# Full-precision query tiles, statistics from x by columns, and a new order of the first units in a hybrid decoder layer

## The chip, the cores and the metric

The kernel runs on all 8 NeuronCores of one Trainium2 chip. Every core gets the same stream of weights and works for 64 of the 512 tokens. The metric is the device time of the slowest core, in microseconds (us); three runs of the kernel before gave 319.27, 319.89 and 320.54, median 319.89. Engines: TensorE (PE; PEld is its weight load), VectorE (DVE), ScalarE (ACT), GpSimd (POOL), and SyncE (SP), which here issues the loads.

## What is computed

```python
def reference(x, mem, g_mix, w_in, ...):              # x 512 x 1024, mem 256 x 1024, float32
    h = x + hybrid_mixer(rmsnorm(x, g_mix), w_in, b_forget, g_fox, g_moba, w_out)
    h = h + memory_cross_attention(rmsnorm(h, g_cross), rmsnorm(mem, g_mem), w_q_mem, w_kv_mem, w_o_mem)
    h = h + conv_glu_ffn(rmsnorm(h, g_ffn), w_up, conv_w, conv_b, w_down)
    return rmsnorm(h, g_final)

def hybrid_mixer(a, w_in, ...):
    q_f, k_f, v_f, f_logit, q_m, k_m, v_m = split(a @ w_in)      # 8 heads of 64 in each group
    c = cumsum(log_sigmoid(f_logit + b_forget))                   # over the tokens, per head
    o_f = softmax(q_f k_f / 8 + c[t] - c[s], causal) @ v_f        # group 0: forgetting attention
    o_m = softmax(q_m k_m / 8 - slope * (t - s), causal) @ v_m    # group 1: 2 blocks, top 3: all past keys
    return concat(rmsnorm(o_f, g_fox), rmsnorm(o_m, g_moba)) @ w_out
```

The change lies in the mixer: the statistics of x, the forget logits, and the projections to keys and queries.

## The kernel before

**Stream and ring.** All weights, and x, come as one stream of entries of 128 x 1024 float32 (512 KB): `("xT", i)`, x by columns (transposed), two k tiles of 128 features by 512 tokens each; `("xs", i)`, x by rows, 128 tokens each; `("w", c)`, weight chunk c. `RING` (from `ring_order`, L93) is their order, `SLOT` and `BEFORE` (L146) say which buffer each takes and which entry must be done with it first. SP issues the loads in ring order (L616), waiting for `BEFORE`; the token rows of the core (`own`), the same transposed (`own_t` into `xot`, 64 tokens and 2 carried ones, "TOK" 66) and the constants (`cst`) are issued between. Group g's chunks start at `W_IN * g`: `KQ_ORDER` (L66) gives four key chunks (K) and four query chunks (Q), then four value chunks (w8 to w11 in group 0).

**Two ways to multiply.** A chunk in `DIRECT` is used in full precision (fp32) from where it landed. Any other is cut into a high and a low part in the fast format fp32r: ScalarE rounds it (`round_w`, L555), VectorE subtracts (`cut_w`, L561), and `mm3` (L1523) makes three matmuls (L1525 to L1527) where one would stand. x is cut in the same way (`round_xt` L755, `cut_xt` L1099), multiplied by its gain.

**The opening, TensorE.** 16 matmuls on zeros (L1661); for each of 8 k tiles two matmuls of the forget logits (`wf`, cut, L1666 and L1667) and the three of key unit K00; then K01, K02; RX, which turns the 1/rms of all tokens into a row (`turn_r`); the queries of group 0 (`t_chunk`, L1558, all 66 tokens by 512 columns, fp32); K03; then value unit V00 (`("V", 0, 0, 0)`, its first half needs w8, its second w9); QT, the turned queries; V01, V02; S0, the first scores (`scores`, L1599 on), which adds the forget sums c; then values, scores and attention products in turn. `PE_STEPS` holds this order from K01 on, `EW_STEPS` the one that **both** ScalarE and VectorE go through; each skips the steps in which it has no part, and otherwise takes them strictly in order. Both lists are written out in `first_steps` (L213).

**The opening, ScalarE and VectorE.** Mean squares of x come from `xs` by rows (`square_rows`, L775, with a sum along the row); `inv_rms` (L563) makes 1/rms by Newton steps; RX copies the turned row to `r_row` (L831). Then, in `EW_STEPS` of group 0: K and KL (a key unit is scaled by `r_row` on VectorE, L1141, rounded on ScalarE, L855, cut on VectorE, L1130); `("W", c)`, the cut of chunk c; C0 (VectorE: logits added up and scaled, L1206 to L1211), C1 (ScalarE: Abs, Exp, Ln of the logits, L839 to L843), C2 (VectorE: difference and running sum, L1216 and L1218), C3 (the sum cut: ScalarE L847, VectorE L1221); QS (VectorE: the queries scaled, L1237) on which TensorE's QT waits; QT (the turned queries cut). The order is RX, K00, K01, KL00, KL01, w7 (the fourth key chunk), K02, w8, KL02, w9, C0, QS, C1, K03, KL03, V00, C2, QT, C3, V01, w10, w11, V02, S0. POOL makes the masks as soon as the constants are in (L675 to L692).

**Group 1** has the same units; of its query chunks 0 and 1 are cut, 2 and 3 are direct. `own_rows` (L1818), in the feed-forward part, already multiplies 64 tokens by two 256-column halves into partitions 0 to 63 and 64 to 127 of one bank (L1825).

Of the kernel before, what the change touches and what calls it, by code (L numbers as in the profile page):

```python
# [65 lines left out]
KQ_ORDER = [[("K", 0), ("K", 1), ("K", 2)] + [("Q", j) for j in range(KT // 2)] + [("K", 3)],  # L66
# [16 lines left out]
DIRECT = {kq_chunk("Q", 0, j) for j in range(KT // 2)} | {kq_chunk("Q", 1, j) for j in (2, 3)} | \  # L83
# [50 lines left out]
FIRST_OF = {kind: e for e, (kind, _) in OPENING.items()}  # L134

# [8 lines left out]
def ring_slots():  # L144
# [4 lines left out]
    for r, e in enumerate(RING):  # L149
        for s in range(n, n + OPENING.get(e, ("", 0))[1]):  # L150
            free[s], n = -1, s + 1
        s = min(free, key=lambda s: (free[s], s)) if r >= RPOS[("w", MEMV0)] else r % RAW
# [5 lines left out]
        if SLOT_KIND[s] == "T":  # L158
# [54 lines left out]
def first_steps():  # L213
# [7 lines left out]
    seen = RPOS[("w", 2)]  # L221
# [37 lines left out]
    def group(g, tail):  # L259
        c0 = W_IN * g  # L260
        S, T, Y = (lambda t: ("S", 5 * g + t)), (lambda t: ("T", 5 * g + t)), (lambda p: ("Y", NPAIR * g + p))
        if g == 0:
            pe.extend([("K", 0, 1), ("K", 0, 2), ("RX",)] + [("Q", 0, j) for j in range(KT // 2)])
            ew.extend([("RX",), ("K", 0, 0), ("K", 0, 1), ("KL", 0, 0), ("KL", 0, 1)])
            cut_chunk(kq_chunk("K", 0, 3))
            ew.append(("K", 0, 2))
            cut_chunk(W_IN - 4)
            ew.append(("KL", 0, 2))
            cut_chunk(W_IN - 3)
            ew.extend([("C0",), ("QS", 0), ("C1",)])  # L270
            unit(("K", 0, 3))
        else:
# [10 lines left out]
            pe.extend([("Q", g, j) for j in range(KT // 2)])  # L283
# [13 lines left out]
        for n in range(2 * NT - 1):  # L297
# [9 lines left out]
            if (g, n) == (0, 2):  # L307
                ew.append(("XO",))
# [20 lines left out]
def hymba_layer(nc, stream, own, own_t, small, const, g_final, out):  # L329
    with ExitStack() as ctx:  # L330
# [20 lines left out]
        xot = sb("xot", [P, KT, TOK])  # L351
        a1_h, a1_l = sb("a1_h", [P, KT, TOK], F32R), sb("a1_l", [P, KT, TOK], F32R)
# [23 lines left out]
        with ExitStack() as early:  # L376
            wf = early.enter_context(nc.sbuf_tensor("wf", [P, KT, ZLOW + NH], F32R))
# [10 lines left out]
        r_q = sb("r_q", [P, 1])  # L388
        r_x = sb("r_x", [P, 1])
# [78 lines left out]
        zeroed, sel_ready, wf_hi, wf_lo = sem("zeroed"), sem("sel_ready"), sem("wf_hi"), sem("wf_lo")  # L468
        xo_scaled, xo_hi, xo_lo = sem("xo_scaled"), sem("xo_hi"), sem("xo_lo")
# [1536 lines left out]
```

## Time and profile before

| | |
|---|---|
| runs, slowest core | 319.27, 319.89, 320.54 us |
| span of the profiled execution, core 7 (no other time of it is given) | 318.8 us |
| spans of the eight cores | 315.1 to 318.8 us |
| busy: TensorE, VectorE, ScalarE, POOL | 303.1, 197.2, 168.5, 34.1 us |
| read from memory | 75.72 MB, 238 GB/s over the span |

The page gives busy time by engine and by line; the timeline gives each instruction with its start, and in brackets how long its engine had been idle before it and what ended that. A matmul of full precision appears as two instructions. Starts of successive matmuls, not their lengths, give their pace, as they are pipelined.

### The profile page before, as it was taken

The page shows a single profiled execution, that of the slowest core. Times are in us where ns is not written, and L with a number is a line of the kernel's source. Part 1 is how long each engine was busy: PE and PEld are TensorE (multiplying, and loading weights), DVE is VectorE, ACT ScalarE, POOL GpSimd, SP SyncE. Part 2 cuts the span into 40 slices and gives each one's busy share as a digit, 9 for nine tenths or more (in the row PEclk, how much of TensorE's full clock was granted, in tenths as well). Part 3 has the DMA queues.
Part 4 walks back from the last instruction along what each step waited for, and adds up shares of the span by engine and source line. Part 5 has one row for each costly group of instructions (what it writes and reads, how often), then busy time and mean ns, then how long its engine had stood idle before and what let it go on. Part 6 is the DMA issues. An engine that isn't in the chain of part 4 may idle for free.

```text
span 318.8 us, 5275 instructions; the slowest of 8 cores (315.1 to 318.8 us)
## 1 busy us (share of the span) xinstructions
PE 303.1 (95%) x1995; PEld 228.7 (72%) x1995; DVE 197.2 (62%) x398; ACT 168.5 (53%) x306; POOL 34.1 (11%) x53
## 2 busy tenths in 40 slices
PE   7699999999999999999999999999889999999981
PEld 6377388998877689999996685997446666566640
DVE  2544877845477747456779679876847776652025
ACT  3567356536543325245448664766649868742012
POOL 3003950010010103302300000000000000000000
PEclk9999999999999999999999999999999999999998
DMA  6999993532533290039995998999999999999931
GB/s 125 295 314 334 331 323 122 143 122 68 197 132 132 83 314 3 0 105 273 322 360 204 261 341 276 290 325 311 311 352 319 349 320 324 328 330 340 341 122 34
DMA packets 21574, 76.33 MB, mean 239 GB/s; under 512 B 2411, under 2 KB 2539, under 8 KB 21549
## 3 DMA queue, kind: packets, MB, share of 16 engines
q1 hardware_dynamic: 21469, 75.73, 73.6%
q8 instruction: 16, 0.26, 0.3%
q0 software_dynamic: 80, 0.26, 0.3%
q14 instruction: 9, 0.07, 0.1%
HBM read 75.72 MB, written 0.26 MB: 238 GB/s over the span
## 4 chain that ended last, share of the span: by engine, by line
PE 77%; DMA 12%; DVE 6%; ACT 2%; SPq 1%; issue 1%; ACTq 0%
PE bank L1525 20%; PE bank L1527 19%; PE bank L1526 19%; DMA more<-stream 6%; PE bank L1825 6%; PE bank L1558 5%; DMA h<-own 4%; PE bank L1569 3%; DMA raw<-stream 2%; DVE w_l L561 2%; PE bank L1631 2%; PE bank L1894 1%; PE bank L1599 1%; PE bank L1600 1%; ACT y_f L913 1%
## 5 line engine op out<-in xcount | busy, mean ns | idle before, releaser
L561 DVE TENSOR_TENSOR w_l<-raw,w_h 128x1024 fp32r<-128x1024 f32 x37 | 45.2, 1231 | 12.7 <-ACT w_h L555 12.7
L555 ACT ACTIVATE w_h<-raw 128x1024 fp32r<-128x1024 f32 x37 | 38.4, 1050 | 6.3 <-PE bank L1527 5.4
L1525 PE MATMUL bank<-w_h,a_l 128*66 128x512 f32 x94 | 38.7, 412 | 1.4 <-DVE a_l L1317 1.2
L1527 PE MATMUL bank<-w_h,a_h 128*66 128x512 f32 x94 | 37.0, 393 | 0.0
L1526 PE MATMUL bank<-w_l,a_h 128*66 128x512 f32 x94 | 37.0, 393 | 0.0
L1525 PE MATMUL bank<-w_h,x_l 128*128 128x256 f32 x128 | 36.8, 287 | 0.0
L1527 PE MATMUL bank<-w_h,x_h 128*128 128x256 f32 x128 | 35.9, 281 | 0.0
L1526 PE MATMUL bank<-w_l,x_h 128*128 128x256 f32 x128 | 35.9, 280 | 0.0
L561 DVE TENSOR_TENSOR w_l<-more,w_h 128x1024 fp32r<-128x1024 f32 x24 | 29.0, 1217 | 3.7 <-ACT w_h L555 3.7
L1525 PE MATMUL bank<-x_h,w_l 128*128 128x512 f32 x64 | 25.9, 404 | 0.0
L555 ACT ACTIVATE w_h<-more 128x1024 fp32r<-128x1024 f32 x24 | 24.8, 1051 | 1.9 <-PE bank L1527 1.9
L1527 PE MATMUL bank<-x_h,w_h 128*128 128x512 f32 x64 | 25.3, 395 | 0.0
L1526 PE MATMUL bank<-x_l,w_h 128*128 128x512 f32 x64 | 25.2, 394 | 0.0
L1525 PEld LDWEIGHTS bank<-w_h,x_l 128*128 128x128 f32 x128 | 24.1, 189 | 0.8 <-issue 0.3
L1526 PEld LDWEIGHTS bank<-w_l,x_h 128*128 128x128 f32 x128 | 24.1, 188 | 0.6 <-issue 0.2
L1527 PEld LDWEIGHTS bank<-w_h,x_h 128*128 128x128 f32 x128 | 24.1, 188 | 0.0
L1525 PEld LDWEIGHTS bank<-w_h,a_l 128*66 128x66 f32 x94 | 12.9, 137 | 10.9 <-DVE a_l L1317 2.2
L1527 PEld LDWEIGHTS bank<-w_h,a_h 128*66 128x66 f32 x94 | 12.8, 136 | 8.9
L1526 PEld LDWEIGHTS bank<-w_l,a_h 128*66 128x66 f32 x94 | 12.9, 137 | 8.0 <-issue 0.9
L1525 PE MATMUL bank<-m_h,w_l 128*128 128x256 f32 x64 | 18.4, 288 | 0.0
L1525 PE MATMUL bank<-w_h,m_l 128*128 128x256 f32 x64 | 18.3, 285 | 0.0
L797 ACT ACTIVATE pr<-lg,minima 128x512 f32<-128x512 f32 (+1 forms) x10 | 7.3, 726 | 20.8 <-DVE minima L1167 20.8
(256 smaller groups left out, 656.3 us busy)
## 6 DMA issues: line engine op xcount, KB each, us to landing
raw<-stream SPq DMA_DIRECT2D x57, 512.0 KB, 9.5
more<-stream SPq DMA_DIRECT2D x47, 512.0 KB, 11.8
more_f<-stream SPq DMA_DIRECT2D x12, 512.0 KB, 13.1
more_m<-stream SPq DMA_DIRECT2D x10, 512.0 KB, 16.4
more_t<-stream SPq DMA_DIRECT2D x4, 512.0 KB, 7.8
k_s<-stream SPq DMA_DIRECT2D x4, 512.0 KB, 11.0
raw<-stream SPq DMA_DIRECT2D x6, 256.0 KB, 7.3
lg<-stream SPq DMA_DIRECT2D x3, 512.0 KB, 18.5
```

Source lines behind the costliest of these rows:

```text
L555: nc.scalar.activation(cut_slot(c)[0], entry(r), ACT.Copy).then_inc(rounded, 1)
L561: nc.vector.tensor_tensor(o_l, entry(r), o_h.bitcast(F32), ALU.subtract).then_inc(split, 1)
L797: nc.scalar.activation(pr[0:rows, t % 2, :], lg[0:rows, t % 2, :], ACT.Exp, scale=-1.0, bias=minima[0:rows, t:t + 1], accum_out=sums[0:row ...
L913: ins = nc.scalar.activation(o[:, k, :], b[:, e * TOK:(e + 1) * TOK], ACT.Copy, scale=col(gain + k))
L1525: nc.tensor.matmul(o, sl, mh, start=start, stop=False)
L1526: nc.tensor.matmul(o, sh, ml, start=False, stop=False)
L1527: return nc.tensor.matmul(o, sh, mh, start=False, stop=stop)
L1558: last = nc.tensor.matmul(o, a_f[:, k, :], w[:, j, :], start=k == first, stop=k == end - 1)
L1569: return nc.tensor.transpose(o, src, ident[0:rows, 0:rows])
L1599: nc.tensor.matmul(both, carried_of(qc, j), k_l[:, j, :], start=first, stop=False)
L1631: last = nc.tensor.matmul(YB[hh * HD:(hh + 1) * HD, 0:TOK], v_f[:, k, p * P + hh * HD:p * P + (hh + 1) * HD], pt[:, n % 2, k, hh * TOK:(hh ...
L1825: ins = nc.tensor.matmul(o[a * OWN:(a + 1) * OWN, 0:256], own(k), w[:, j, a * 256:(a + 1) * 256], start=k == first, stop=k == last_k)
```

## The change

- x by rows is not loaded. ScalarE squares the four `xT` entries as they stand (`square_x`), VectorE adds them up (`add_square`, and the two halves of the sum), and four matmuls with a column of ones inside K02 give the sums per token (`x_summed`). The 1/rms turn (`turn_r`) is inside K03.
- The forget logits are made in full precision from `xT` and the gained `wf`: 8 matmuls with 8 columns of weights, to four strips of 32 partitions (`forget_logits`); C0 adds the four up.
- The first six entries, xT and w0, w1, take slots that open late in the kernel (`EARLY`), so the first 14 entries wait for no slot. w1 comes ahead of the last two `xT`; w0 and w1 are cut in halves, and K00 and K01 are interleaved (`first_keys`). The warm-up is 10 matmuls instead of 16.
- All four key units come ahead of the queries, K03 into a bank of its own.
- The queries of both groups are direct: 64 own tokens by two 256-column halves side by side, then the 2 carried tokens by four 128-column quarters (`queries`). QS scales them with one operation and four small ones; QT turns three 128 x 128 blocks. The cut of `xot` (XO) goes.
- The order of `EW_STEPS` in group 0 becomes RX, K00, K01, KL00, KL01, C0, K02, C1, w8, KL02, K03, w9, C2, KL03, C3, QS, V00, QT, V01, w10, w11, V02, S0.

The core of the diff (the logits' and queries' functions and all that the text speaks of):

```diff
--- before.py
+++ after.py
-KQ_ORDER = [[("K", 0), ("K", 1), ("K", 2)] + [("Q", j) for j in range(KT // 2)] + [("K", 3)],
+KQ_ORDER = [[("K", p) for p in range(NPAIR)] + [("Q", j) for j in range(KT // 2)],
...
-DIRECT = {kq_chunk("Q", 0, j) for j in range(KT // 2)} | {kq_chunk("Q", 1, j) for j in (2, 3)} | \
+DIRECT = {kq_chunk("Q", 0, j) for j in range(KT // 2)} | {kq_chunk("Q", 1, j) for j in range(KT // 2)} | \
...
+    order = [("xT", 0), ("w", 0), ("xT", 1), ("w", 1), ("xT", 2), ("xT", 3), ("w", 2), ("w", 3)]
+    for c in range(4, NW):
...
+EARLY = [M0, V0, M0 + 1, V0 + 1, M0 + 2, M0 + 3]
...
-            pe.extend([("K", 0, 1), ("K", 0, 2), ("RX",)] + [("Q", 0, j) for j in range(KT // 2)])
-            ew.extend([("RX",), ("K", 0, 0), ("K", 0, 1), ("KL", 0, 0), ("KL", 0, 1)])
-            cut_chunk(kq_chunk("K", 0, 3))
-            ew.append(("K", 0, 2))
+            pe.extend([("K", 0, 2), ("K", 0, 3)] + [("Q", 0)])
+            ew.extend([("RX",), ("K", 0, 0), ("K", 0, 1), ("KL", 0, 0), ("KL", 0, 1), ("C0",), ("K", 0, 2), ("C1",)])
             cut_chunk(W_IN - 4)
-            ew.append(("KL", 0, 2))
+            ew.extend([("KL", 0, 2), ("K", 0, 3)])
             cut_chunk(W_IN - 3)
-            ew.extend([("C0",), ("QS", 0), ("C1",)])
-            unit(("K", 0, 3))
+            ew.extend([("C2",), ("KL", 0, 3), ("C3",), ("QS", 0)])
...
         unit(("V", g, 0, 0))
-        if g == 0:
-            ew.append(("C2",))
         unit(("QT", g))
-        if g == 0:
-            ew.append(("C3",))
...
         def _(act):
             for i in range(4):
                 round_xt(i)
-            round_w(act, 1)
-            square_rows("xs", 0)
-            square_rows("xs", 1)
+            square_x(0)
+            square_x(1)
             round_w(act, 2)
-            square_rows("xs", 2)
+            square_x(2)
+            square_x(3)
...
+            round_w(act, 3)
...
+            act.wait_ge(x_summed, 1)
+            act.wait_ge(z_done, 2)
+            for q, part_ in enumerate((fz[1], fz[2], s_low[0:NH, :])):
+                nc.scalar.activation(part_, YB[32 * (q + 1):32 * (q + 1) + NH, :], ACT.Copy).then_inc(z_low, 1)
...
                 elif kind == "RX":
+                    act.wait_ge(rq_ready, 1)
+                    nc.scalar.activation(r_q[OWN:2 * OWN, :], r_q[0:OWN, :], ACT.Copy)
+                    for q in range(NPAIR):
+                        last = nc.scalar.activation(r_qc[32 * q:32 * q + CARRY, :], rinv(S_X, NT, TOK)[OWN:TOK, :],
+                                                    ACT.Copy, scale=-HD ** -0.5)
+                    last.then_inc(rq_copied, 1)
                     act.wait_ge(r_turned, 1)
...
         def _(dve):
+            add_square(1)
             cut_w(dve, 2)
+            add_square(2)
+            add_square(3)
+            dve.wait_ge(x_added, 3)
+            nc.vector.tensor_tensor(pr[:, 0, :], pr[:, 0, :], pr[:, 1, :], ALU.add).then_inc(x_added, 1)
+            cut_w(dve, 3)
+            dve.wait_ge(x_summed, 1)
...
                 elif kind == "C0":
                     nc.vector.tensor_tensor(fz[3], YB[0:NH, :], fz[1], ALU.add).then_inc(f_dve, 1)
+                    for n, part_ in enumerate((fz[2], s_low[0:NH, :])):
...
+                        nc.vector.tensor_tensor(fz[3], fz[3], part_, ALU.add).then_inc(f_dve, 1)
...
                 elif kind == "QS":
-                    nc.vector.tensor_scalar(q_tok[0:TOK, :], SC[1][0:TOK, :], r_q[0:TOK, :], None, ALU.mult)\
-                      .then_inc(q_ready, 1)
+                    nc.vector.tensor_scalar(q_tok[:, 0:256], SC[1][:, 0:256], r_q[:, :], None, ALU.mult)
+                    for q in range(NPAIR):
+                        rows = slice(32 * q, 32 * q + CARRY)
+                        last = nc.vector.tensor_scalar(q_tok[rows, 256:384], SC[1][rows, 256:384], r_qc[rows, :], None,
+                                                       ALU.mult)
...
         def _(pe):
+                    if (c, k) == (NPAIR - 2, 3):
+                        pe.wait_ge(x_added, 4)
+                        for i in range(NT):
+                            last = nc.tensor.matmul(PT[1][:, i:i + 1], pr[:, 0, i * P:(i + 1) * P], ones_col,
+                                                    start=True, stop=True)
+                        last.then_inc(x_summed, 1)
+                    if (c, k) == (NPAIR - 1, 2):
+                        turn_r(NT, 1)
...
+            def queries(g):
...
+                for j in range(KT // 2):
+                    chunk_ready(pe, kq_chunk("Q", g, j))
+                    w = entry(RPOS[("w", kq_chunk("Q", g, j))])
+                    for e in range(2):
+                        k = 2 * j + e
+                        for a in range(2):
+                            nc.tensor.matmul(SC[1][a * OWN:(a + 1) * OWN, 0:256], xot[:, k, 0:OWN],
+                                             w[:, 512 * e + 256 * a:512 * e + 256 * (a + 1)], start=k == 0, stop=k == KT - 1)
+                for j in range(KT // 2):
...
+                        for q in range(NPAIR):
+                            last = nc.tensor.matmul(SC[1][32 * q:32 * q + CARRY, 256:384], xot[:, k, OWN:TOK],
+                                                    w[:, 512 * e + P * q:512 * e + P * (q + 1)], start=k == 0, stop=k == KT - 1)
+                    last.then_inc(used, 1)
...
-            for _ in range(16):
+            for _ in range(10):
                 nc.tensor.matmul(PJ[1][:, :], c_hl[:, 0:P], c_hl[:, :], start=True, stop=True)
...
+            def forget_logits(n):
+                for q in range(4):
+                    k = 4 * n + q
+                    last = nc.tensor.matmul(YB[32 * q:32 * q + NH, :], wf[:, k, :],
+                                            entry(RPOS[("xT", k // 2)])[:, (k % 2) * SEQ:(k % 2 + 1) * SEQ],
+                                            start=n == 0, stop=n == 1)
+                last.then_inc(z_done, 1)
...
+            for k in range(3):
+                first_keys(0, k)
+            for k in range(3):
+                first_keys(1, k)
+            for k in range(3, KT):
+                first_keys(0, k)
+                if k % 4 == 3:
+                    forget_logits(k // 4)
+                first_keys(1, k)
```

In `k_tile` the two inserted pieces stand after the three matmuls of tile k.

## Rows read from the trace of the kernel before

**Rows 1.** Cores: span from first to last instruction, mean granted clock.

```profile
core 0: 315.1 us, clock 0.993
...
core 7: 318.8 us, clock 0.996
```

**Rows 2.** Stretches, core 7: start:end, length, busy us per engine, clock, DMA share, GB/s.

```profile
56.00:64.00 8.00, 8.00 (x61) 7.36 (x60) 6.91 (x13) 4.69 (x7) 0.00 (x0) 1.00 0.54 155
240.00:280.00 40.00, 40.00 (x260) 24.38 (x258) 29.52 (x54) 32.15 (x57) 0.00 (x0) 1.00 1.01 329
```

**Rows 3.** Timeline, TensorE, core 0: start us, us, engine, line, operation.

```profile
51.60 0.41 PE L1599 MATMUL bank<-k_l,qc 128*48 128x512 f32 x1 [0.39 <-issue]
```

**Rows 4.** Timeline, TensorE, core 7.

```profile
1.61 5.92 PE L1661 MATMUL bank<-c_hl 128*128 128x512 f32 x16 [1.61 <-POOL c_hl L668]
...
10.42 0.43 PE L1666 MATMUL bank<-x_l,wf 128*40 128x512 f32 x1 [1.73 <-DVE x_l L1099]
...
36.20 3.60 PE L1558 MATMUL bank<-more,xot 128*66 128x512 f32 x8
...
45.23 0.28 PE L1525 MATMUL bank<-w_h,x_l 128*128 128x256 f32 x1
...
48.08 0.41 PE L1569 MATMUL bank<-cst,q_tok 66*128 66x66 f32 x4
...
54.65 0.40 PE L1599 MATMUL bank<-k_l,qc 128*48 128x512 f32 x1 [0.39 <-issue]
```

**Rows 5.** Timeline, VectorE, core 7.

```profile
28.22 0.17 DVE L577 TENSOR_SCALAR ms<-ss 128x5 f32<-128x5 f32 x1 [4.24 <-ACT raw L775]
...
33.49 1.29 DVE L1141 TENSOR_TENSOR k_s<-bank,r_row 128x512 f32<-128x512 f32 x2 [0.83 <-ACT r_row L831]
34.88 3.13 DVE L1130 TENSOR_TENSOR k_l<-k_s,k_h 128x512 fp32r<-128x512 f32 x2
...
41.40 1.23 DVE L561 TENSOR_TENSOR w_l<-raw,w_h 128x1024 fp32r<-128x1024 f32 x1 [1.65 <-ACT w_h L555]
...
45.40 0.68 DVE L1209 TENSOR_TENSOR pr<-pr,r_row 8x512 f32<-8x512 f32 x1
46.12 0.47 DVE L1211 TENSOR_SCALAR pr<-pr,vec 8x512 f32<-8x512 f32 x1
46.52 0.73 DVE L1237 TENSOR_SCALAR q_tok<-bank,r_q 66x512 f32<-66x512 f32 x1
...
51.71 1.21 DVE L1218 TENSOR_TENSOR_SCAN pr<-y_f,pr 8x512 f32<-8x512 f32 x1
...
53.87 0.68 DVE L1221 TENSOR_TENSOR c_hl<-pr,c_hl 8x512 fp32r<-8x512 f32 x1
```

**Rows 6.** Timeline, ScalarE, core 7.

```profile
13.70 1.34 ACT L755 ACTIVATE x_h<-raw,vec 128x512 fp32r<-128x512 f32 x2 [1.13 <-DMA raw<-stream]
15.43 1.34 ACT L755 ACTIVATE x_h<-raw,vec 128x512 fp32r<-128x512 f32 x2 [0.40 <-DMA raw<-stream]
...
32.79 0.60 ACT L831 ACTIVATE r_row<-bank 128x512 f32<-128x512 f32 x1 [2.12 <-PE bank L1569]
...
40.32 1.99 ACT L555 ACTIVATE w_h<-raw 128x1024 fp32r<-128x1024 f32 x2
46.12 0.72 ACT L839 ACTIVATE lg<-pr,vec 8x512 f32<-8x512 f32 x1 [3.81 <-DVE pr L1209]
...
48.81 0.63 ACT L843 ACTIVATE lg<-lg 8x512 f32<-8x512 f32 x1
```

**Rows 7.** Chain that ended last, core 7: start us, us, what.

```profile
239.37 3.60 PE bank L1825 x32
...
243.60 0.24 PE bank L1526
```

**Rows 8.** Stretches at the end, core 0.

```profile
308.00:310.00 2.00, 0.00 (x0) 0.00 (x0) 1.80 (x11) 0.63 (x4) 0.00 (x0) 1.00 0.02 4
310.00:311.00 1.00, 0.00 (x0) 0.00 (x0) 0.82 (x6) 0.08 (x1) 0.00 (x0) 0.80 0.00 0
```

More of the change, by code:

```diff
@@ L151, in ring_slots @@
             free[s], n = -1, s + 1
-        s = min(free, key=lambda s: (free[s], s)) if r >= RPOS[("w", MEMV0)] else r % RAW
+        if r < len(EARLY):
+            s = EARLY[r]
+        elif r < RPOS[("w", MEMV0)]:
+            s = (r - len(EARLY)) % RAW
+        else:
+            s = min(free, key=lambda s: (free[s], s))
         before.append(last.get(s))
@@ L282, in group @@
             ew.append(("MS",))
-            pe.extend([("Q", g, j) for j in range(KT // 2)])
+            pe.append(("Q", g))
             cut_after(c0 + 4)
@@ L351, in hymba_layer @@
         xot = sb("xot", [P, KT, TOK])
+        with ExitStack() as early:
+            y_sq = early.enter_context(nc.sbuf_tensor("y_sq", [P, TOK], F32))[:, :]
+            y_acc = early.enter_context(nc.sbuf_tensor("y_acc", [P, 2, TOK], F32))
         a1_h, a1_l = sb("a1_h", [P, KT, TOK], F32R), sb("a1_l", [P, KT, TOK], F32R)
@@ L664, in _ @@
         def _(pool):
[L666 removed]
+            for t in (c_hl, q_h, q_l, qc):
                 v = t[:, :, :].rearrange("p a b -> p (a b)") if len(t.shape) == 3 else t[:, :]
@@ L1646, in unit @@
                     pe.wait_ge(q_ready, s[1] + 1)
-                    for p in range(NPAIR):
-                        last = turn(o[:, p * TOK:(p + 1) * TOK], q_tok[0:TOK, p * P:(p + 1) * P], TOK)
+                    for p in range(3):
+                        last = turn(o[:, p * P:(p + 1) * P], q_tok[:, p * P:(p + 1) * P], P)
                 elif s[0] == "V":
@@ L1656, in unit, with first_keys @@
                     last.then_inc(pj_done, 1)
-            pe.wait_ge(zeroed, 2)
-            for _ in range(16):
+            pe.wait_ge(zeroed, 1)
+            for _ in range(10):
                 nc.tensor.matmul(PJ[1][:, :], c_hl[:, 0:P], c_hl[:, :], start=True, stop=True)
-            pe.wait_ge(wf_lo, 1)
-            wh, wl = w_view(0, "F")
-            for k in range(KT):
+            def forget_logits(n):
+                pe.wait_ge(wf_gained, 1)
+                for q in range(4):
[4 more added lines that the diff above has]
+                last.then_inc(z_done, 1)
+            def first_keys(c, k):
+                wh, wl = w_view(c, "F")
+                o, half = PJ[c][:, :], k // (KT // 2)
+                pe.wait_ge(rounded, max(X_PIECE[k], W_PIECE[c][half]))
+                nc.tensor.matmul(o, wh[:, k, :], x_h[:, k, :], start=k == 0, stop=False)
                 pe.wait_ge(split, X_PIECE[k])
-                nc.tensor.matmul(YB[0:ZLOW + NH, :], wf[:, k, :], x_l[:, k, :], start=k == 0, stop=False)
-                last = nc.tensor.matmul(YB[0:ZLOW + NH, :], wf[:, k, :], x_h[:, k, :], start=False, stop=k == KT - 1)
+                nc.tensor.matmul(o, wh[:, k, :], x_l[:, k, :], start=False, stop=False)
+                pe.wait_ge(split, W_PIECE[c][half])
+                last = nc.tensor.matmul(o, wl[:, k, :], x_h[:, k, :], start=False, stop=k == KT - 1)
                 if k == KT - 1:
-                    last.then_inc(z_done, 1)
-                if k in (0, KT // 2):
-                    pe.wait_ge(split, W0_PIECE[k // (KT // 2)])
-                last = mm3(PJ[0][:, :], wh[:, k, :], wl[:, k, :], x_h[:, k, :], x_l[:, k, :], k == 0, k == KT - 1)
-            last.then_inc(used, 1)
+                    last.then_inc(used, 1)
+            for k in range(3):
[7 more added lines that the diff above has]
+                first_keys(1, k)
             for s in PE_STEPS:
```

196 lines of the change are left out of this document (104 added, 92 removed).

## Prediction

> **What bounds the kernel now.** I read the page first; then the cores, of which 7 is the slowest with a span of 318.8 us, 3.7 us behind core 0 [rows 1]; then the busy time by stretch; then the timelines of TensorE, ScalarE and VectorE over the first 60 us. The stretches split the span in two. From 56 us on TensorE hardly stops: 8.00 of 8 us at 56 to 64, 40.00 of 40 at 240 to 280, where the stream's DMA share is 1.01 as well [rows 2]. So a delay at 56 us finds no idle stretch later that would swallow it. The cores bear this out by themselves: the first scores matmul (L1599, which I call S0) starts at 51.60 us on core 0 and at 54.65 on core 7 [rows 3, 4], 3.05 us apart, and the spans are 3.7 us apart [rows 1]. The change is therefore worth what it does to the start of S0, plus what it does to the second group's queries.
>
> What releases S0 at 54.65? Not TensorE. S0 needs the low half of the forget sums (step C3), which VectorE ends at 53.87 + 0.68 = 54.55 [rows 5]. Ahead of that stands one chain of small steps that VectorE and ScalarE hand to each other, and it begins where the row of 1/rms is copied out (step RX, L831: 32.79 + 0.60 = 33.39) [rows 6]. From there to the end of C3 are 21.2 us. TensorE lives beside it: queries until 39.8, the fourth key unit, V00 at 45.23, the turned queries (QT) at 48.08, V01, V02, then S0 [rows 4]. It is neither early nor late.
>
> **The change, up to the row of 1/rms.** Gone are four loads of x by rows (2.1 MB; worth nothing by themselves, as nothing on the chain waits for the stream once x is in), their four squares, and 16 matmuls of the forget logits (0.23 to 0.24 us each in the chain, like all cut ones of 512 columns [rows 7], 3.7 us). The squares come from x by columns: four squares on ScalarE (1.0 us each, by L555 of the same size [rows 6]), three full sums and a half on VectorE (1.2 each, 0.65), four one-column matmuls inside the third key unit. x itself lands later, since chunk w1 is now ahead of it: its pairs came 1.73 us apart (13.70 and 15.43 [rows 6]), so the last lands near 17 instead of 15.4, is cut by 19, and the two key units interleaved with it end at 16.7 + 8 x 0.70 + the second four logit matmuls. Those are full precision, 8 columns of weights by 512, four in four column strips. Ends: one after the other they cost 0.88 each (four took 3.5 us, L1558 [rows 4]), 3.5 per four; less than 0.88 per four is not possible, as each strip streams all 512 columns. The nearest row has two strips at once: 32 half-width instructions in 3.60 us where one at a time gives some 7 [rows 7]. I take 1.1 per four, near the lower end, since the two strips of that row cost little more than one. TensorEngine Tiling of the Trainium skill (Performance Considerations) gives up to 32 weight columns a tiling factor of 4; no row here shows four strips, and by the page alone a four would cost 0.88 and the sum below be 0.4 us less.
>
> So the first two units end near 23.4 (before: 25.5). The third reaches its fourth k at 26.2. ScalarE gets through two squares, w2, two squares by 23.4; VectorE's sums end at 26.0 and its cut of w3 at 27.2, or 29.0 if POOL's mask work, now moved here by the earlier constants, holds it as it held the two L1130 cuts (3.13 us for what is 1.3 otherwise [rows 5]). 1/rms started at 28.22 and its row was out at 33.39, 5.2 us later [rows 5, 6]; five tiny copies are added on ScalarE in front of that copy, partly beside the turn, 0.3. So the row is out at 32.9 to 34.5. I take 33.6: **no gain here**, though TensorE then holds all four key units by 36.4 and the queries by 42 (3.60 + carried 2.3), where it was 45.2.
>
> **The change, from the row to S0.** This is where I expect the result. The two engines work through one list in order, and the list changes. T is the end of the row's copy. VectorE: two key scalings to T+1.4 (1.29 [rows 5]); two cuts to 2.8; C0, now five operations instead of three (four at 0.71 start to start, by 45.40 and 46.12, one at 0.42 [rows 5]), to 6.1; third key scaled, 6.75. ScalarE: its high half, 7.35; then C1, which now stands **ahead of w8**: Abs to Ln took 46.12 to 48.81 + 0.63, 3.3 us [rows 6], to 10.6; w8 rounded, 1.0, 11.6. VectorE has stood still for 5 us and cuts w8 (1.23 [rows 5]) to 12.85. Only now can V00 start: 33.6 + 12.9 = 46.5, later than 45.23, after 4 us in which TensorE has nothing to do. Then KL02 and the fourth key scaled, 14.1; ScalarE: its high half and w9, 15.7; VectorE cuts w9, 16.95, and V00's second half starts; C2 (0.71 and the scan, 1.21 [rows 5]), 18.85; last key cut and C3, 20.2. That is 1 us less than the 21.2 of before, so as a chain it gained. But QS, which fed the turned queries at 47 us, is now **behind C3**: one operation of 256 columns and four on 2 rows by 128. Before it was one of 0.73 [rows 5]; I take 0.5 + 4 x 0.2, ends 0.7 and 3, and q is ready at T+21.5. TensorE waits in QT for it, and V01 and V02 are queued behind QT: 0.4 + 2 x 2.85 (V00: 45.23 to 48.08 [rows 4]) put S0 at T+27.65 = 61.25. Against 54.65 that is **+6.6 us**. Before, those two units ran beside the chain; now they come after it.
>
> TensorE's clock: in the three waits (4.2, 2.6 and 3 us) it may fall. At the end of the span core 0 has no matmul in 308 to 310 and its granted clock is still 1.00 (2.4 GHz); in 310 to 311 it is 0.80 on average, on its way to 0.50 (1.2 GHz) [rows 8]. At the start 16 matmuls take 5.92 us [rows 4], where 16 x 0.24 [rows 7] are 3.84: a start at the lower pace cost 2.1. If V01 starts like that it loses as much. Ends 0 and 2.1; I take 1.1, the middle, since core 0's clock fell after a wait shorter than the longest of these, and V00's two halves run in between.
>
> Second group: two query chunks lose their cuts (2 x 2.2 us on VectorE and ScalarE, off the path, TensorE being the engine that is never idle there). On TensorE 12 matmuls at 0.23 and four full-width fp32 (3.5) were 6.3; now 3.60 [rows 7] and 32 carried ones of 128 columns, 1.75 if four at once, 7 if singly: 5.35 to 10.6, I take 6.2, so 0. Slots of those chunks come free by use instead of by cut: w23 is loaded only after the queries, but wanted five units of 2.85 later; cover gone, it would cost a landing of about 3 us. w8 and w9 stand four places earlier in the ring, and ScalarE rounded them without a DMA wait at 40.32 [rows 6], so no load is late there.
>
> **Sum.** 318.8 + 6.6 + 1.1 + 0 = 326.5 of span. The profile gives no time of its own beyond the span; the runs shown (319.27 to 320.54, median 319.89) lie 1.1 over it in the middle. 326.5 + 1.1 = **327.6**.
>
> **Rivals.**
> 1. Faster: the key units ahead of the queries pay. For it: TensorE has everything up to the queries 3 us earlier. It decides at the cut of w9: were it done by 43.5 and QS before C2, TensorE would never wait, and S0 would follow C3 at T+20.2 = 53.8, -0.8; with T at 31.2 (no hold by POOL, small copies hidden) -3.2: 316.7. Against: the list has C1 ahead of w8, and both engines take it in order, as their timelines follow the old list. Chance 0.06.
> 2. No change: S0 keeps to C3 (-0.8), or the loss stays under 1.6 because some 5 us of the chain run beside each other that I laid end to end: 319.9. Against: each handover above needs the other engine's result. Chance 0.05.
> 3. The clock is low wherever TensorE waits. The warm-up is 10 matmuls instead of 16, with a wait behind it, so the interleaved units may also run at the lower pace: T later by 2 (some 4 us of units at half pace), and V01 the full 2.1: 327.6 + 2 + 1 = 330.6. For it: the fall on core 0; against: the wait of 1.73 us ahead of 10.42, after which the clock stayed up [rows 4]. Chance 0.15. TensorE: Matmul & The Clock Gate of the Trainium skill (HAM oscillation) says that long waits between bursts bring the lower clock back so that each burst runs cold; by that rule this rival is the forecast, and core 0's fall agrees with it.
> 4. Strips do not overlap beyond two, or not at all: logits 3.5 per four (T + 2.4) and carried queries 7 (+4.4, second group): 334.4. Chance 0.05.
>
> **Numbers.** The forecast holds 0.69. Its terms move it by -0.7 to +0.9 (T), 0 to +1.8 (key cuts beside POOL), -0.6 to +1.7 (QS) and -1.1 to +1.0 (clock); with the runs' own spread of 0.6 and not all ends at once that is 324.5 to 331.5. Taking rival 3 in and leaving out rivals 1, 2 and 4 (0.16) gives the range 323.5 to 332. A measurement can tell 0.5%, 1.6 us, from no change. Slower is the forecast with rivals 3 and 4, less 0.01 for its lowest end: 0.88; same 0.06; faster 0.06.
>
> **What would show it.** ScalarE: Ln ahead of w8's rounding, which starts 10 to 11 us after the row. TensorE: waits for the cuts of w8 and w9 (L561) ahead of V00 and inside it, and for QS ahead of QT until about 55; S0 near 61; from there everything as before, shifted. Wrong would be a row of 1/rms before 30 us, QT without a wait, or a shift at S0 that is gone by 300 us.

## The result, and the profile after

The changed kernel takes 341.6 us (median of 4 runs, 340.84 to 342.14) where the kernel before, on the same chip, takes 319.89: **1.067 times as long, 95% interval 1.064 to 1.070**. Medians and ratios here and below leave out slow runs, more than 1.5% above the fastest of their kernel (one of the four before, 329.06 us). In a later set of runs the changed kernel took 343.04 us, 1.063 (1.057 to 1.070). Forecast were 327.6 us and a range that ended at 332: the direction is right, the size is 14 us short.

The page of the changed kernel, of its slowest core; the clock is in tenths, one digit for 8.5 us:

```profile
span 339.4 us, 5601 instructions; the slowest of 8 cores (335.1 to 339.4 us)
PE 307.9 (91%) x2151; PEld 237.1 (70%) x2151; DVE 203.7 (60%) x412; ACT 168.0 (50%) x306; POOL 34.5 (10%) x53
PEclk9699985899999995999999999999999999999997
HBM read 73.63 MB, written 0.26 MB: 218 GB/s over the span
```

The span is 20.6 us longer, and the clock has three dips: near 10 us, near 55, near 130. The TensorE timeline of this core, 5 (start, duration, line, tiles, count, in brackets the idle time ahead and what ended it):

```profile
16.34 1.04 PE L1755 MATMUL bank<-more_m,r_row 128*8 128x512 f32 x8
...
42.72 1.93 PE L1646 MATMUL bank<-raw,xot 128*2 128x128 f32 x64
49.68 0.55 PE L1574 MATMUL bank<-w_h,x_l 128*128 128x256 f32 x1 [5.03 <-DVE w_l L580]
...
53.66 0.58 PE L1574 MATMUL bank<-w_h,x_l 128*128 128x256 f32 x1 [1.09 <-DVE w_l L580]
...
58.83 0.87 PE L1651 MATMUL bank<-cst,q_tok 128*128 128x128 f32 x3 [2.24 <-DVE q_tok L1286]
...
66.50 0.40 PE L1681 MATMUL bank<-k_l,qc 128*48 128x512 f32 x1
...
131.35 0.88 PE L1651 MATMUL bank<-cst,q_tok 128*128 128x128 f32 x3 [8.61 <-DVE q_tok L1286]
...
137.15 0.53 PE L1681 MATMUL bank<-k_l,qc 128*48 128x512 f32 x1
```

Three waits in the opening, as argued: for w8, for w9, for QS. S0 comes at 66.50 instead of 54.65 [rows 4]. But a fourth wait, the longest, stands in the second group: 8.61 us ahead of its turned queries (QT1). The last row is that group's first scores (S5), 70.65 us behind S0. In the kernel before the distance was 60.0, by this row of its core 7:

```profile
114.65 0.40 PE L1599 MATMUL bank<-k_l,qc 128*48 128x512 f32 x1
```

The stretches around the waits (start:end, length, busy time of each engine, clock, DMA share, GB/s):

```profile
48.00:52.00 4.00, 2.32 (x11) 2.35 (x12) 2.43 (x3) 1.50 (x3) 0.00 (x0) 0.59 1.01 274
52.00:56.00 4.00, 2.91 (x14) 2.62 (x14) 3.58 (x4) 0.87 (x2) 0.00 (x0) 0.50 0.82 291
...
124.00:128.00 4.00, 0.00 (x0) 0.00 (x0) 1.83 (x2) 1.47 (x2) 0.00 (x0) 0.90 0.92 284
128.00:132.00 4.00, 0.65 (x4) 0.68 (x4) 3.59 (x11) 0.81 (x3) 0.62 (x2) 0.50 1.07 298
132.00:136.00 4.00, 4.00 (x21) 4.00 (x20) 1.00 (x4) 0.89 (x4) 0.00 (x0) 0.50 0.90 334
```

TensorE has nothing in 124 to 128; from 128 its clock is 0.50, the lower of its two levels (1.2 GHz), also while it works full time again. What ScalarE and VectorE do then tells why. ScalarE:

```profile
36.08 0.60 ACT L860 ACTIVATE r_row<-bank 128x512 f32<-128x512 f32 x1
...
46.70 0.63 ACT L872 ACTIVATE lg<-lg 8x512 f32<-8x512 f32 x1
47.24 1.04 ACT L574 ACTIVATE w_h<-more 128x1024 fp32r<-128x1024 f32 x1
...
51.31 1.04 ACT L574 ACTIVATE w_h<-more 128x1024 fp32r<-128x1024 f32 x1
...
124.56 1.06 ACT L574 ACTIVATE w_h<-raw 128x1024 fp32r<-128x1024 f32 x1 [13.28 <-DMA raw<-stream]
```

VectorE:

```profile
28.64 0.16 DVE L1219 COPY ss<-bank 128x4 f32<-128x4 f32 x1 [1.55 <-PE bank L1588]
...
29.63 1.14 DVE L614 TENSOR_TENSOR rm<-rs 128x5 f32<-128x5 f32 x1
30.81 1.23 DVE L616 TENSOR_TENSOR rm<-rm,mh 128x5 f32<-128x5 f32 x1
...
48.31 1.23 DVE L580 TENSOR_TENSOR w_l<-more,w_h 128x1024 fp32r<-128x1024 f32 x1 [4.86 <-ACT w_h L574]
...
57.26 1.42 DVE L1286 TENSOR_SCALAR q_tok<-bank,r_qc 2x128 f32<-2x128 f32 x4
...
125.72 1.23 DVE L580 TENSOR_TENSOR w_l<-raw,w_h 128x1024 fp32r<-128x1024 f32 x1 [11.32 <-ACT w_h L574]
126.87 0.68 DVE L1169 TENSOR_TENSOR k_s<-bank,r_row 128x512 f32<-128x512 f32 x1
...
129.78 1.42 DVE L1286 TENSOR_SCALAR q_tok<-bank,r_qc 2x128 f32<-2x128 f32 x4
```

ScalarE stands 13.28 us at the load of w23, the last value chunk of group 1. VectorE waits behind it, and only then scales the group's fourth key unit (126.87) and the queries (QS1, 129.78), though the queries had been in their bank since 119.7 and the key unit longer. In the new `EW_STEPS` the cut of w23 stands ahead of K13, KL13, Y3, MS and QS1. In the old list it stood behind QS1. It moved unseen: each cut is placed by the chunk that had its cut slot last, and with w16 and w17 direct all later chunks move two slots up, so that w23 now follows w15, the chunk of K13, and no longer w17. And w23 takes the ring slot of w16, a query chunk, which is now free only when the queries have used it.

The sum of the forecast beside the profiled run:

| | forecast | measured | differs |
|---|---|---|---|
| row of 1/rms out (T) | 33.6 | 36.68 | +3.1 |
| T to S0, with the clock's 1.1 | 28.75 | 29.82 | +1.1 |
| S0 to S5 | 60.0 | 70.65 | +10.65 |
| S5 to the end | 204.15 | 202.25 | -1.9 |
| span | 326.5 | 339.4 | +12.9 |

### The profile page after: what moved, and what is told of

Read it like the earlier page. It is cut to its first block, busy times and chain, and to the rows that moved or that the text cites. A ratio compares the mean times of both kernels' runs of the same rounds, so it can differ in the third digit from the quotient of the medians.

```text
span 339.4 us, 5601 instructions; the slowest of 8 cores (335.1 to 339.4 us)
## 1 busy us (share of the span) xinstructions
PE 307.9 (91%) x2151; PEld 237.1 (70%) x2151; DVE 203.7 (60%) x412; ACT 168.0 (50%) x306; POOL 34.5 (10%) x53
## 4 chain that ended last, share of the span: by engine, by line
PE 78%; DVE 9%; ACT 4%; DMA 4%; issue 3%; SPq 0%; DVEq 0%; ACTq 0%
PE bank L1574 18%; PE bank L1576 17%; PE bank L1575 17%; PE bank L1924 11%; PE bank L1651 4%; DVE w_l L580 2%; DMA more_m<-stream 2%; DMA raw<-stream 2%; PE bank L1617 2%; PE bank L1765 1%; PE bank L1713 1%; PE bank L1767 1%; PE bank L1769 1%; ACT w_h L574 1%; PE bank L1639 1%
## 5 line engine op out<-in xcount | busy, mean ns | idle before, releaser
L580 DVE TENSOR_TENSOR w_l<-raw,w_h 128x1024 fp32r<-128x1024 f32 x31 | 37.8, 1231 | 14.9 <-ACT w_h L574 14.9
L1574 PE MATMUL bank<-w_h,x_l 128*128 128x256 f32 x128 | 39.8, 311 | 6.1 <-DVE w_l L580 6.1
L580 DVE TENSOR_TENSOR w_l<-more,w_h 128x1024 fp32r<-128x1024 f32 x27 | 32.7, 1222 | 14.3 <-ACT w_h L574 14.3
L574 ACT ACTIVATE w_h<-raw 128x1024 fp32r<-128x1024 f32 x31 | 32.1, 1051 | 16.3 <-DMA raw<-stream 13.3
L574 ACT ACTIVATE w_h<-more 128x1024 fp32r<-128x1024 f32 x27 | 28.1, 1051 | 1.7 <-PE bank L1576 1.7
L1574 PE MATMUL bank<-x_h,w_l 128*128 128x512 f32 x48 | 19.4, 404 | 0.0
L1576 PE MATMUL bank<-x_h,w_h 128*128 128x512 f32 x48 | 19.0, 395 | 0.0
L1575 PE MATMUL bank<-x_l,w_h 128*128 128x512 f32 x48 | 18.9, 394 | 0.0
L1576 PE MATMUL bank<-m_h,w_h 128*128 128x256 f32 x64 | 18.0, 281 | 0.0
L1575 PE MATMUL bank<-m_l,w_h 128*128 128x256 f32 x64 | 18.0, 281 | 0.0
```

The lines of the kernel that those rows point to most:

```text
L574: nc.scalar.activation(cut_slot(c)[0], entry(r), ACT.Copy).then_inc(rounded, 1)
L580: nc.vector.tensor_tensor(o_l, entry(r), o_h.bitcast(F32), ALU.subtract).then_inc(split, 1)
L1574: nc.tensor.matmul(o, sl, mh, start=start, stop=False)
L1575: nc.tensor.matmul(o, sh, ml, start=False, stop=False)
L1576: return nc.tensor.matmul(o, sh, mh, start=False, stop=stop)
```

## The experiments

Each run gives its median, the ratio to the kernel before on the same chip, and, of its profiled execution's slowest core, T and the same three distances:

| | us | ratio, 95% | T | T to S0 | S0 to S5 | S5 to end |
|---|---|---|---|---|---|---|
| before (first profile) | 319.89 | 1 | 33.39 | 21.26 | 60.00 | 204.2 |
| changed | 341.6 | 1.067 (1.064, 1.070) | 36.68 | 29.82 | 70.65 | 202.3 |
| g3_changed_again | 343.04 | 1.063 (1.057, 1.070) | 37.94 | 29.71 | 69.60 | 205.5 |
| e1_w23_late | 336.39 | 1.044 (1.040, 1.049) | 37.52 | 29.71 | 62.01 | 205.6 |
| e2_old_order | 334.03 | 1.037 (1.031, 1.043) | 37.09 | 21.22 | 69.17 | 204.8 |
| e5_qs_early | 332.96 | 1.034 (1.029, 1.038) | 37.84 | 26.97 | 62.20 | 203.8 |
| g2_c1_behind_w9 | 330.19 | 1.023 (1.017, 1.029) | 39.24 | 22.75 | 61.85 | 205.2 |
| e3_both | 326.12 | 1.012 (1.008, 1.017) | 38.19 | 19.70 | 61.77 | 204.5 |
| f1_w23_behind_turn | 323.63 | 1.008 (1.006, 1.010) | 35.50 | 21.20 | 59.22 | 205.1 |
| f2_pool_held | 324.39 | 1.010 (1.007, 1.012) | 34.67 | 23.17 | 59.22 | 204.9 |
| f3_warm16 | 323.17 | 1.006 (1.005, 1.008) | 36.41 | 21.96 | 59.19 | 204.1 |
| f4_sums_early | 319.41 | 0.994 (0.991, 0.997) | 33.78 | 18.64 | 59.22 | 204.6 |
| g4_masks_not_held | 320.48 | 0.996 (0.993, 0.999) | 35.13 | 18.29 | 59.19 | 205.7 |
| g1_tensor_kept_busy | 339.61 | 1.054 (1.046, 1.062) | 36.27 | 28.25 | 66.99 | 206.0 |

T differs by up to 4.8 us between the cores of one run, so it is read over the cores; the last column shows nothing of the edits, and the tail's 1.9 us of the first profile did not come again in the second.

**The second group's wait, and the order of the first group.** Two edits of the list, alone and together. Of e2, and of e5 and g2 further on, the list is written out in place of the edited lines.

```diff
 e1_w23_late, group 1                       # w23 behind QS1
-                if p >= 2:
+                if p == 2:
                     cut_after(c0 + p)
...
             ew.append(("QS", g))
+            cut_after(c0 + 3)
```

> The changed kernel with one step of the second group moved: w23 is rounded and cut behind QS1 (the query scaling of the second group) instead of ahead of the fourth key unit's scaling. Theory A (two delays, both made by the order of steps on ScalarE and VectorE; this one is the wait of 8.61 us of TensorE ahead of the second group's turned queries, and the low clock behind it): that wait falls below 1 us, the granted clock stays at 1.00 around it, the first scores matmul of the second group comes at 126.5 instead of 137.15 us, and the time falls by 10.65 us, less up to 1.8 us that the tail has already given back: 331 us (330 to 333). Theory B (the full-precision query tiles and the clock themselves cost the time, and the order only shows where it is waited for): the wait moves to the unit that reads w23 or to the queries, and the time stays above 338 us.

```diff
 e2_old_order, group 0
-ew: RX K00 K01 KL00 KL01 C0 K02 C1 w8 KL02 K03 w9 C2 KL03 C3 QS V00 QT
+ew: RX K00 K01 KL00 KL01 K02 w8 KL02 w9 C0 QS C1 K03 KL03 V00 C2 QT C3
```

> The changed kernel with the first group's list of steps put back into the old order: w8 and w9 rounded and cut ahead of the forget sums (C0), QS between C0 and C1, the fourth key's scaling behind C1, C2 behind V00, C3 behind QT. The second group is left as it is. Theory A (the opening's delay of 11.85 us is 2.4 us of a later row of 1/rms and some 9.4 us of order): the row of 1/rms still comes at 36.7 us, V00 starts right behind the queries at 45 us, the first scores matmul comes at 57.1 us (56.3 to 58.5) instead of 66.50, and the time is 332 us (331 to 334). Rival (the order costs little, since TensorE runs V01 and V02 slowly at the low clock whatever stands ahead of them, and the forget sums become the last step instead): scores from 62 us, time 337 to 341 us.

> Both edits at once: the old order of steps in the first group, and w23 behind QS1 in the second. Theory A: the two delays add, so 341.6 - 9.4 - 10.65 = 321.5 us, and the tail's waits for the stream at the end of the span, gone in the changed kernel, come back and take up to 1.5 us of it: 321.5 to 323, against 320.2 of the kernel before; what is left is the row of 1/rms 2.4 to 3.3 us late. Rival B (the new queries and the missing loads cost time of their own): 325 us or more, with TensorE waits of over 1 us that neither the kernel before nor the changed one shows.

Both are causes: S0 to S5 falls by 8.6 us in e1, T to S0 by 8.6 in e2 (averaged over the eight cores of each, 7.8 and 9.5), and together they take the ratio from 1.067 to 1.012. But e1 brought less than the 10.65 us expected, and e3 stays above the 1.009 that its expected 323 us make. In e1 S0 to S5 is still 2.0 us above the 60.0 of before, and its own profile shows where. ScalarE of e1:

```profile
125.14 1.06 ACT L576 ACTIVATE w_h<-raw 128x1024 fp32r<-128x1024 f32 x1 [8.40 <-DMA raw<-stream]
126.11 0.34 ACT L929 ACTIVATE a_h<-y_f,vec 128x66 fp32r<-128x66 f32 x1
126.35 0.36 ACT L902 ACTIVATE q_h<-bank 64x256 fp32r<-64x256 f32 x1
```

TensorE of e1:

```profile
129.24 0.63 PE L1683 MATMUL bank<-k_l,qc 128*48 128x512 f32 x1 [2.61 <-DVE qc L1298]
```

ScalarE still stands at w23, now in front of the turned queries' rounding (126.35), and the scores wait 2.61 us for that. So w23 has to go behind QT1:

> As e3_both, but w23 is rounded and cut behind the second group's turned queries (QT1), not between QS1 and them. Theory: what e3_both still loses in the second group (its scores come 61.8 us after the first group's, 60.0 in the kernel before) is ScalarE standing at the load of w23 while QT1 waits in its bank, 2.4 us of waiting and a spell at the lower clock behind it. Expected: first scores of the two groups 60.0 to 60.4 us apart, no wait ahead of the second group's scores, time 1.6 us below e3_both and 1.007 of the kernel before. Rival (the full-precision query matmuls take the extra time): distance still 61 us or more, time within 0.5 us of e3_both.

S0 to S5 is 59.2 us (60.0 to 60.4 were expected), and TensorE has no wait there. That is 0.8 less than before, about what the new queries save by themselves (5.5 us from start to end where 6.3 were laid out for the old ones).

**Which steps of the opening's list.** The kernel that ran as e5_qs_early also holds e1's edit, which its expectation does not say; it is read against e1.

```diff
 e5_qs_early (with e1): ... K03 w9 QS C2 KL03 C3 V00 QT
 g2_c1_behind_w9 (with e1): ... C0 K02 w8 KL02 K03 w9 C1 QS C2 KL03 C3 V00 QT
```

> The changed kernel with QS alone moved: behind the cut of w9 and ahead of C2, instead of behind C3. It prices the QS part of the opening by itself. Theory A (first scores follow QS by the turn, V01 and V02): QS starts at 53.6 instead of 56.9 us, the first scores matmul comes at 63.3 (62.5 to 64) instead of 66.50, and the time is 338.4 us (337.5 to 339.2); the remaining 6.2 us of the order belong to C1 ahead of w8. Rival (the clock: TensorE has waited for w8 and w9 and runs V01 and V02 at the lower pace until 62 us in any case, and the forget sums, now 1.9 us later, are last): scores at 65.5 or later, time 340.5 us or more.

> w23 behind QS1 (as in e1_w23_late) and, in the first group's list, two steps moved: C1 (Abs, Exp, Ln) behind the rounding and cut of w8 and w9, and QS behind C1, ahead of C2. All else stays in the changed kernel's order, C0 too. Theory: the order's 10 us in the opening are QS (3.4 us) and C1 ahead of w8 (the rest), and nothing else of the new list costs. Expected: V00 starts within 2 us of the end of the queries, first scores 19.5 to 21 us behind the row of 1/rms (28 to 30 in the changed kernel), time as in e3_both, 1.013 of the kernel before (1.010 to 1.018). Rival (C0 ahead of w8, or the later fourth key, costs too): first scores 23 us or more behind the row, 1.022 or more.

QS behind C3 costs 2.7 us of T to S0 and 3.4 of the time (e1 to e5; 3.2 were expected). C1 ahead of w8 costs another 4.2 (e5 to g2), and 1.1% of the time, some 3.4 us; the two ran on different chips, so the ratios are compared. But g2 does not reach e3: 3.0 us of T to S0 are left (2.3 averaged over the cores), close to the rival's outcome and not the theory's. TensorE of g2:

```profile
49.02 0.36 PE L1576 MATMUL bank<-w_h,x_l 128*128 128x256 f32 x1 [1.80 <-DVE w_l L582]
52.99 0.58 PE L1576 MATMUL bank<-w_h,x_l 128*128 128x256 f32 x1 [2.32 <-DVE w_l L582]
```

V00 still waits for w8 and, in its middle, for w9. What g2 keeps of the new order ahead of these cuts is C0 (3.4 us on VectorE) and, ahead of w9, the fourth key unit's scaling; these two were not separated.

**The clock.** Nothing is moved; TensorE only works in its waits.

```diff
+            def keep_busy(n):
+                for _ in range(n):
+                    nc.tensor.matmul(PT[1][:, :], x_h[:, 0, 0:P], x_h[:, 0, :], start=True, stop=True)
...
+                if s[0] == "QT":
+                    keep_busy((8, 34)[s[1]])
...
                     queries(s[1])
+                    if s[1] == 0:
+                        keep_busy(19)
```

> The changed kernel, with nothing moved; TensorE gets matmuls of 512 columns whose result nobody reads in the three places where it waits: 19 behind the first group's queries, 8 ahead of the first turned queries, 34 ahead of the second group's. They fit into the waits (4.4 of 5.0 us, 1.9 of 2.2, 7.9 of 8.6). Theory: besides the waits themselves the low clock behind them costs the changed kernel about 4 us. Expected: granted clock 1.00 in 48 to 64 and 124 to 140 us, first scores of the first group 1.7 us earlier (7.8 us behind the turned queries become 6.1), of the second group another 2.3 us; time 4 us less, 1.055 of the kernel before (1.051 to 1.059). Rival (the clock costs nothing, since the scores and what follows wait for VectorE anyway): 1.064 or more.

> The changed kernel once more, unaltered, as a measure for the other runs on this chip. Expected: 1.067 of the kernel before; scores of the two groups 68.5 to 71 us apart on all cores.

Stretches of g1, TensorE alone:

```profile
56.00:60.00 4.00, 2.38 (x18) 1.00 0.28 114
...
128.00:132.00 4.00, 4.00 (x33) 1.00 1.03 303
```

The clock stays at 1.00 in 124 to 140 us on all cores and in 48 to 64 on six of eight. T to S0 falls by 1.5 us and S0 to S5 by 2.6 against g3; the medians differ by 3.4. The two ratios' intervals overlap, so the size is read from the trace: some 4 us of the changed kernel's loss are the lower clock behind the waits, the rest are the waits themselves and the later row of 1/rms. The Trainium skill's rule that long waits bring the lower clock back (TensorE: Matmul & The Clock Gate, HAM oscillation) agrees with these rows. Rival 3, the low clock wherever TensorE waits, was still 11 us short (330.6), as it held only the opening's waits.

**The row of 1/rms.** f2 holds POOL's masks back, f3 adds the 16 warm-up matmuls of the kernel before, f4 moves three additions.

```diff
 f2 (with f1)
             pool.wait_ge(const_landed, 16)
+            pool.wait_ge(rq_ready, 1)
 f3 (with f2)
-            for _ in range(10):
+            for _ in range(16):
 f4 (with f3): C0's three sums of strips go ahead of the wait for r_row
-                elif kind == "C0":
+                elif kind == "RX":
-                    dve.wait_ge(masks, 3)
                     nc.vector.tensor_tensor(fz[3], YB[0:NH, :], fz[1], ALU.add).then_inc(f_dve, 1)
...
+                elif kind == "C0":
                     dve.wait_ge(r_row_ready, 1)
...
                 elif kind == "C1":                 # ScalarE; C0 waited for these masks before
+                    act.wait_ge(masks, 3)
```

> As f1, with GpSimd's mask work held until VectorE has made 1/rms. Theory: GpSimd's masks, moved to 21 to 39 us by the earlier constants, stretch the 1/rms chain on VectorE (4.4 to 5.7 us from the copy of the sums to the spread, 3.3 in the kernel before, single steps of 0.17 us taking 1.1 to 1.2). Expected: that chain 2.7 to 3.3 us, the row of 1/rms 1.5 to 2.3 us earlier, of which 0.5 to 1 is given back where the masks now run beside the key cuts and the forget sums: time 1.2 us below f1 (0.5 to 2). Rival (the stretch only moves): the steps behind the row take as much longer, first scores as late as in f1, time within 0.4 us of it or above.

> As f2, with 16 warm-up matmuls at the start as in the kernel before, in place of the 10 of the changed one. Theory: with 10 the warm-up ends at 5.9 us, TensorE then waits 1 to 2 us for x and w0 and works a third of the time, and on the late cores its granted clock is 0.50 from 10 to 16 us, which costs the interleaved key units 2 to 3 us. Expected: granted clock 1.00 in 8 to 18 us on all cores, the row of 1/rms of the latest core 1 to 2 us earlier, time 1.2 us below f2 (0.5 to 2). Rival (the landing of x and the sums on VectorE set the row of 1/rms, or the clock falls all the same): time within 0.4 us of f2.

> As f3, with the three additions of the forget logits' strips (2.1 us on VectorE) taken out of the forget sums behind the row of 1/rms and put ahead of the wait for it, 1.2 us of which VectorE has idle there. Theory: behind the row VectorE is the engine that is never idle and sets when the turned queries and the scores start, so the first scores come 1.0 us earlier (0.6 to 1.5) and the time is 1.0 us below f3, at or under the kernel before. Rival (TensorE's own order sets it, from the queries on): within 0.4 us of f3.

> As f4_sums_early, but GpSimd's mask work is no longer held until 1/rms is made. Theory (f4's gain is the sums' 2.1 us put into time that VectorE waits, and the holding back of the masks matters, since it makes 1/rms early enough for that time to exist): the 1/rms chain takes 4.5 to 5.6 us instead of 2.7, the row comes 1 to 2 us later, of which half comes back as the masks no longer run beside the cuts: time 1 us above f4, 0.997 of the kernel before. Rival (the masks only take their time in one place or the other, as f1 and f2 did not differ): within 0.4 us of f4, 0.992 to 0.995.

VectorE of f2, core 5:

```profile
29.32 0.17 DVE L621 TENSOR_TENSOR rm<-rs 128x5 f32<-128x5 f32 x1
29.52 0.17 DVE L623 TENSOR_TENSOR rm<-rm,mh 128x5 f32<-128x5 f32 x1
...
34.77 1.29 DVE L1177 TENSOR_TENSOR k_s<-bank,r_row 128x512 f32<-128x512 f32 x2 [2.55 <-ACT r_row L868]
...
39.70 1.47 DVE L587 TENSOR_TENSOR w_l<-more,w_h 128x1024 fp32r<-128x1024 f32 x1 [1.65 <-ACT w_h L581]
```

With the masks held, the steps that took 1.14 and 1.23 us take 0.17 and the chain from the copy of the sums to the spread row 2.9 us instead of 6.3. So POOL had stretched it. Which of its instructions did shows in VectorE, then POOL, of the changed kernel, core 1:

```profile
27.78 0.17 DVE L616 TENSOR_TENSOR rm<-rm,mh 128x5 f32<-128x5 f32 x1
...
28.58 1.23 DVE L623 SCALAR_TENSOR_TENSOR rs<-rm,rs 128x5 f32<-128x5 f32 x1
29.85 1.22 DVE L614 TENSOR_TENSOR rm<-rs 128x5 f32<-128x5 f32 x1
```

```profile
26.37 2.05 POOL L703 TENSOR_SCALAR fc_mask<-mc_bias 16x512 f32<-16x512 f32 x1
28.50 1.28 POOL L705 TENSOR_TENSOR dist<-dist,f_mask 128x512 f32<-128x512 f32 x1
29.75 1.28 POOL L706 TENSOR_TENSOR mc_bias<-mc_bias,fc_mask 16x512 f32<-16x512 f32 x1
```

The two long steps lie beside POOL's two TENSOR_TENSOR instructions and end with them. Beside its TENSOR_SCALAR of 2.05 us the steps keep their 0.17. The Trainium skill says that a VectorE instruction with two SBUF inputs contends with a GpSimd one that reads SBUF (SBUF — State Buffer, Who interferes with whom). These rows agree for L705 and L706, and do not for L703, which reads SBUF too.

But f2 was not faster than f1: the rival held. VectorE now waits 2.55 us for the row, since the turn of 1/rms stands at a fixed place in K03 and TensorE is not there yet, and the masks run beside the cuts instead (1.47 for 1.23). That wait is 2.54 to 2.57 us on all sixteen cores of f2 and f3, so with the masks held TensorE alone sets when the row comes, 6.0 us behind the copy of the sums.

What holds TensorE up is in part its start. In 8 to 18 us its granted clock reads 0.50 for a while on seven of eight cores of the changed kernel and of f1, on six of f2 (63 of the 80 cores of all ten runs with 10 warm-up matmuls), on one of f3, two of f4, none of g4 and none of the kernel before. TensorE of f2 and of f3, core 1 in both:

```profile
12.00:14.00 2.00, 2.00 (x4) 0.50 0.98 377
14.00:16.00 2.00, 2.00 (x6) 0.50 1.06 371
```

```profile
12.00:14.00 2.00, 2.00 (x7) 1.00 1.01 380
14.00:16.00 2.00, 2.00 (x12) 1.00 1.10 350
```

The clock's rows miss some of it. On core 5 of f2, the one shown above, they read 1.00 from 8 to 18 us, and yet the matmuls there start 0.43 us apart at first and 0.23 later:

```profile
12.49 0.63 PE L1777 MATMUL bank<-x_h,w_l 128*128 128x512 f32 x1
12.92 0.63 PE L1773 MATMUL bank<-x_h,w_h 128*128 128x512 f32 x1
...
15.33 0.40 PE L1777 MATMUL bank<-x_h,w_l 128*128 128x512 f32 x1
15.56 0.39 PE L1773 MATMUL bank<-x_h,w_h 128*128 128x512 f32 x1
```

By this pace 79 of the 80 cores with 10 warm-up matmuls are slow for a while, and the same 3 of 32 with 16. So six warm-up matmuls more mostly remove the slow stretch. T, averaged over the cores, goes from 34.65 us (f2) to 33.42 (f3), the time from 1.010 to 1.006; those intervals overlap, so the faster start is shown and the gain of about 1 us is likely, no more.

f4 was to bring 1.0 us and brought some 4 (1.006 to 0.994). T to S0 falls by 3.3. VectorE does the three sums in the 2.55 us that f2 and f3 leave it idle, not in 1.2 as I had it, which takes the wait ahead of QT from 2.97 us to 0.85. And that wait no longer has the low clock behind it: QT to S0 took 7.6 us in f3 and takes 6.4 in f4. TensorE of f3, then of f4:

```profile
50.74 0.87 PE L1659 MATMUL bank<-cst,q_tok 128*128 128x128 f32 x3 [2.97 <-DVE q_tok L1294]
```

```profile
45.99 0.52 PE L1660 MATMUL bank<-cst,q_tok 128*128 128x128 f32 x3 [0.85 <-DVE q_tok L1295]
```

f4 is faster than both kernels, by 0.6% (0.4 to 0.9) than the one before. Whether its hold on POOL helps stays open: g4 without it is 0.2% slower, inside both intervals, and lies between the theory's number and the rival's.

## Why the prediction was wrong, step by step

- **What bounds the kernel**: right. A delay at S0 is there at the end, S5 to the end being 202 to 206 us in all fourteen profiles.
- **Second group, "wanted five units of 2.85 later"**: the step that failed, and most of the miss. I placed w23 by the value unit that reads it, far behind, and overlooked that it is read first by ScalarE and VectorE, whose list takes steps strictly in order, and that the list itself had moved. So the term that I put at 0 was 10.65 us: 8.61 of TensorE waiting and the low clock behind it. That "w23 is loaded only after the queries" was right. The landing took 6 us (loads from 118.45, rounding at 124.56), not 3. By f1 the whole of it was avoidable, and the queries' own cost "0" was really -0.8.
- **T, "no gain here", 33.6**: mis-sized by 3.1. The chain began 0.5 us later than 33.6 implies (28.64 for 28.1). From there I took the old 5.2 us and 0.3; it took 8.0. POOL's masks, which I let hold only w3's cut, held the 1/rms steps themselves; with the masks held back it takes 6.0 (f2), so 2.0 us are theirs, and 0.5 the fixed place of the turn in K03. Rival 3's slow start of the interleaved units was there too, on all eight cores by the matmuls' pace.
- **T to S0, 27.65**: the chain came as laid out (V00 at T + 13.0 for 12.9, q ready at T + 22.0 for 21.5), on the right order of steps; e2, e5 and g2 give 8.6, 2.7 and 4.2 us for the list, QS and C1. The 3.0 left in g2 (by its list C0 and the fourth key ahead of the cuts, which no run separates) were in the sum but not named as a cause.
- **Clock, 1.1 of 0 to 2.1**: QT to S0 took 7.67 us where 6.1 were laid out, so 1.6, inside the ends. Behind the wait that I had not seen it cost another 2.6.
- **Four strips, 1.1 per four logits and 2.3 for the carried queries**: 1.04 and 1.93. The factor of 4 that TensorEngine Tiling of the Trainium skill gives (Performance Considerations) would make the first an estimated 0.88; 3.5 us to 1.04 is a factor of 3.4, near it. In the second group's sum I had 2.6 for the carried queries and not 2.3, which changed nothing.
- **Range**: its upper end came from terms of the opening alone; for the second group it held nothing but 0. The landing of 3 us that was priced beside it, and its cover, belonged in it.

## What to carry to other kernels

Where two engines work through one list in order, a step that waits for a load or another engine delays every step behind it, whoever needs those: after any change write the new list out whole, the far parts too, and look at what stands behind each wait. A slot freed by use instead of by a cut moves the load that follows into it, and a placement rule that counts cut slots moves all later cuts. And price a wait of TensorE with the slower pace that follows it.

## What the runs showed that was not expected

- VectorE steps on 5 elements per partition took 1.14 and 1.23 us instead of 0.17 beside POOL's TENSOR_TENSOR instructions.
- The start: 10 warm-up matmuls end at 5.2 to 5.9 us, and matmuls then run at half the pace for a while on 79 of 80 cores; with 16 on 3 of 32 (f3, f4, g4, before). The clock's rows show it on 63 of the 80.
- The same wait does not always bring the low clock. After 2.25 to 2.28 us ahead of QT, in the 6 us from QT on, it was low for a part on 12 of the 24 cores of e2, e3 and f1, where T to S0 is 1.2 to 1.6 us longer than on the others. After 2.96 to 2.98 us it was low on 14 of the 16 cores of f2 and f3, after 0.84 to 0.86 on none of the eight of f4.
